# Weights in load order and modulation weights transposed, in a two-block transformer kernel

**Trace summary.** The page is one execution under the profiler, slowest core; times in us unless marked ns, Lnnn a source line. Parts: engine busy times, 40 slices in busy tenths (PEclk is TensorE's granted clock), DMA queues, the critical chain, the costliest instruction groups (busy, mean ns, idle before and its releaser), DMA issues.

```text
span 2517.8 us, 26413 instructions
## 1 busy us (share of the span) xinstructions
PE 2292.5 (91%) x10473; PEld 1862.7 (74%) x10473; DVE 1555.7 (62%) x1666; ACT 981.8 (39%) x970; POOL 43.5 (2%) x89
## 2 busy tenths in 40 slices
PE   6999988899999779898999788879699999999997
PEld 6767877677878558676888775567588888888886
DVE  5777657754775667757678636867844444444445
ACT  3343454333344433433434354332443343443441
POOL 0000000000000000000000001100000000000000
PEclk9999989899999889898999889979799999999999
DMA  7877727843887329636886601038555656656653
GB/s 237 306 247 244 251 102 258 291 165 125 279 301 240 115 100 337 219 133 243 279 309 224 211 29 68 0 126 323 196 191 189 195 184 191 193 183 191 192 183 117
DMA packets 247368, 501.56 MB, mean 199 GB/s; under 512 B 8624, under 2 KB 23744, under 8 KB 243824
## 3 DMA queue, kind: packets, MB, share of 16 engines
q1 hardware_dynamic: 247184, 500.24, 58.3%
q10 hardware_dynamic: 96, 0.10, 0.0%
HBM read 496.06 MB, written 4.24 MB: 199 GB/s over the span
## 4 chain that ended last, share of the span: by engine, by line
PE 83%; DVE 9%; ACT 3%; DMA 2%; issue 2%; SPq 0%; ACTq 0%; DVEq 0%
PE products L1894 72%; PE transposed L1944 2%; DMA raw<-in_w_in_a 1%; DVE mod_sum L1255 1%; DVE w_low L1234 1%; PE aside L2132 1%; PE transposed L2285 1%; ACT w_high L797 1%; PE aside L1922 1%; DVE h_weights_t L1765 1%; PE products L2273 1%; PE aside L2273 1%; PE transposed L1987 0%; PE transposed L2314 0%; DVE h_masked L1738 0%
## 5 line engine op out<-in xcount | busy, mean ns | idle before, releaser
L1234 DVE TENSOR_TENSOR w_low<-raw,w_high 128x2048 fp32r<-128x2048 f32 (+3 forms) x360 | 795.1, 2220 | 718.0 <-ACT w_high L797 717.0
L797 ACT ACTIVATE w_high<-raw 128x2048 fp32r<-128x2048 f32 (+3 forms) x360 | 667.7, 1859 | 1094.9 <-PE products L1894 760.6
L1894 PE MATMUL products<-w_high,x_high 128*128 128x512 f32 (+3 forms) x2352 | 920.4, 391 | 26.1 <-DVE w_low L1234 19.0
L1894 PE MATMUL products<-w_low,x_high 128*128 128x512 f32 (+3 forms) x2352 | 908.9, 386 | 0.0
L1894 PE MATMUL products<-w_high,x_low 128*128 128x512 f32 (+3 forms) x2352 | 908.4, 386 | 0.0
L1894 PEld LDWEIGHTS products<-w_high,x_high 128*128 128x128 f32 x2352 | 450.0, 191 | 129.0 <-issue 46.0
L1894 PEld LDWEIGHTS products<-w_high,x_low 128*128 128x128 f32 x2352 | 449.0, 191 | 85.6
L1894 PEld LDWEIGHTS products<-w_low,x_high 128*128 128x128 f32 x2352 | 449.9, 191 | 83.6 <-issue 1.4
L1255 DVE SCALAR_TENSOR_TENSOR mod_sum<-raw,cond_columns,mod_sum 128x512 f32<-128x512 f32 x360 | 270.9, 752 | 13.9 <-DMA raw<-in_w_mod 1.2
L1894 PE MATMUL products<-w_high,u_high 128*128 128x512 f32 x512 | 199.9, 390 | 0.0
L1894 PE MATMUL products<-w_high,u_low 128*128 128x512 f32 x512 | 199.3, 389 | 0.0
(11 more groups left out here) (335 smaller groups left out, 1453.7 us busy)
## 6 DMA issues: line engine op xcount, KB each, us to landing
raw<-in_w_mod SPq DMA_DIRECT2D x96, 1024.0 KB, 5.2
raw<-in_w_up SPq DMA_DIRECT2D x64, 1024.0 KB, 5.4
raw<-in_w_down SPq DMA_DIRECT2D x64, 1024.0 KB, 5.0
raw<-in_w_in_a SPq DMA_DIRECT2D x40, 1024.0 KB, 5.5
raw<-in_w_in SPq DMA_DIRECT2D x40, 1024.0 KB, 6.0
raw<-in_w_ple_gate SPq DMA_DIRECT2D x32, 1024.0 KB, 5.0
raw<-in_w_in_b SPq DMA_DIRECT2D x32, 1024.0 KB, 5.8
raw<-in_w_o_a SPq DMA_DIRECT2D x16, 1024.0 KB, 7.5
```

The source lines that it names most:

```text
L797: act.activation(m.hi[:, j, 0:st.kq, 0:st.width], m.raw[:, j, 0:st.kq, 0:st.width], ACT.Copy).then_inc(m.s_w_high, 1)
L1234: dve.tensor_tensor(m.lo[s], m.raw[s], m.hi[s].bitcast(F32), ALU.subtract).then_inc(m.s_raw_used, 1)
L1894: ins = pe.matmul(bank, x[:, x0 + kk, a], wt[(slice(None),) + w], start=first and kk == 0 and n == 0, stop=last and kk == st.kq - 1 and n ...
```

**Starting point.**

| what | value |
|---|---|
| time, median of three runs | 2514.79 us |
| the three runs | 2510.97, 2517.81, 2514.79 us |
| span of the profiled execution | 2517.8 us (its own time: 2517.81) |
| PE, DVE, ACT busy | 2292.5, 1555.7, 981.8 us |
| DMA, mean over the span | 199 GB/s |

**Reference program.**

```python
x = first_block(x, p, positions, w_in_a, w_o_a, ...)   # layers A and B, below
# layer A: proj = x @ w_in_a, an index score picks keys per query, softmax attention,
#          (o * silu(gate)) @ w_o; layer B: x @ w_kv, x @ w_in_b, stick-breaking attention
# after each: x = layer_norm(ALPHA * x + h); x = x + (p_i @ w_p) * sigmoid(x @ w_g)

cond = jax.nn.silu(c)                                  # [1, 2048]
mod = cond @ w_mod + b_mod                             # w_mod [2048, 12288]
shift_a, scale_a, gate_a, shift_m, scale_m, gate_m = split(mod, 6)
h = rmsnorm(x, pre_mix_g) * (1.0 + scale_a) + shift_a
proj = h @ w_in                                        # q_lat, kv_lat, hq, forget gates, ...
mix = concat([mla(...), hgrn2_bidir(...)]) @ w_out
x = x + gate_a * rmsnorm(mix, post_mix_g)
h = rmsnorm(x, pre_mlp_g) * (1.0 + scale_m) + shift_m
y = square(relu(h @ w_up)) @ w_down
x = x + gate_m * rmsnorm(y, post_mlp_g)
```

**Modification.** The weights are packed on the host, so that each quarter is one contiguous block in DRAM in the order in which it is loaded, with 8 KB for each partition instead of four pieces of 2 KB. x comes a second time, transposed (`x_t`), in four chunks that SP issues in turn with the quarters of the first unit; PE's transposes of x ahead of the first stage go, and ACT and DVE split `x_t` directly. The inputs of the per-layer embeddings come transposed as well (`p_t`), so PE's transposes of them and ACT's copy go, and `w_ple` is packed.

The modulation weights come transposed, as 96 tiles of 128 outputs by 2048. A tile is one load into the ring and one DVE operation (L1236 after), which multiplies it by `cond_row` (Silu of the condition, repeated over 128 partitions) and accumulates along the row into one column of `mod_columns`. Two tiles go with most units, after the differences of the quarters j = 1 and j = 3, in a_qkv to ple1, c_hq to c_hg, and in two units of each turn of mlp; a_idx, c_mla, uq, ukv, c_out and the first units of some stages have none. PE transposes `mod_columns` three times (after b_kvq, after c_mla, in mlp); DVE adds the bias three times, and ACT stores three times. The hardware loops of the stages are written out, but for mlp.

```diff
+    ("a_idx", 4, (0, 0, 0, 0), 4, 276), ("a_qkv", 6, (2, 2, 2, 2, 2, 2), 4, 512), ("a_gate", 4, (2, 2, 2, 2), 4, 512),
+    ("a_out", 4, (0, 2, 2, 2), 4, 512), ("ple0", 4, (0, 2, 2, 2), 4, 512),
...
+    ("c_mla", 2, (0, 0), 4, 416), ("uq", 1, (0,), 4, 384), ("ukv", 1, (0,), 2, 512),
+    ("c_out", 4, (0, 0, 0, 0), 4, 512), ("mlp", 32, (0, 2, 2, 0, 0, 0, 0, 0) * 4, 4, 512),
...
+MODS_FIRST, MODS_MIXER, MODS_LAST = 32, 80, 96
...
+def tile_at(st, u, j):
+    if st.mods[u] and j % 2:
+        return st.t0[u] + j // 2, quarter_at(st, u, j) + 1
+    return None
...
-    bring(m.const[:], d.consts, m.s_const_landed)
-    bring(m.crow[:], d.c.rearrange("o (k p) -> (o k) p", p=P), m.s_const_landed)
-    bring(m.res[:], d.x.rearrange(tokens, p=P), m.s_x_landed)
+    for j in range(4):
+        bring(m.x0t[:, 4 * j:4 * j + 4, :], d.x_t[:, 4 * j:4 * j + 4, :], m.s_xt_landed[j])
+        load_quarter(a_idx, 0, j, d.w["a_idx"][0, j])
...
+    bring(m.cond[:], rows(d.c, D), m.s_cond_landed)
+    bring(m.const[:], d.consts, m.s_const_landed)
...
     def x_rows():
-            sp.wait_ge(m.s_t_free[b], 26)
-        sp.wait_ge(m.s_mod_stored, 16 * 21)
+            sp.wait_ge(m.s_t_free[b], 21 - b)
+        sp.wait_ge(m.s_mod_stored, 48)
...
     for c in range(4):
-        high_columns(4 * c, 2)
-        high_unit("a_idx", 0, 0, [c])
+        act.wait_ge(m.s_xt_landed[c], 16)
+        act.activation(m.xh[:, 4 * c:4 * c + 4, :], m.x0t[:, 4 * c:4 * c + 4, :], ACT.Copy).then_inc(m.s_x_high_ready, 1)
+        high_unit("a_idx", 0, [c])
+    mod_bias(0, MODS_FIRST)
+    act.wait_ge(m.s_cond_landed, 16)
+    act.activation(m.cond[:], m.cond[:], ACT.Silu).then_inc(m.s_cond_ready, 1)
...
+            dve.tensor_tensor(m.lo[:, j, 0:n], m.raw[:, at % 4, 0:n], m.hi[:, j, 0:n].bitcast(F32), ALU.subtract).then_inc(m.s_raw_used, 1)
+            tile = tile_at(st, u, j)
+            if tile:
+                mod_tile(tile[0], tile[1], turn)
             if aside:
                 aside(j)
...
+        stt(w, w, 1.0, m.cond[:], ALU.mult, ALU.mult, accum_out=column).then_inc(m.s_raw_used, 1)
+
+    def mod_rows(part, first, last):
+        dve.wait_ge(m.s_mod_turned, part)
+        dve.wait_ge(m.s_brow_landed, 16 * part)
+        dve.wait_ge(m.s_mod_stored, 16 * part)
+        n = last - first
+        dve.tensor_tensor(m.modr[0:n, :], m.u[0:n, 0, 0:P], m.brow[0:n, :], ALU.add).then_inc(m.s_mod_row, 1)
...
-                pe.matmul(m.u[0:1, 0, :], m.ones[:, 0:1], m.acc[:], start=True, stop=True).then_inc(m.s_mod_summed, 1)
+    def mod_turn(first, last):
+        n = last - first
+        pe.transpose(m.u[0:n, 0, 0:P], m.modc[:, first:last], m.ident).then_inc(m.s_mod_turned, 1)
```

More of the change, by code:

```diff
@@ L81, in plan, with quarter_at @@
         nxt = STAGES[n + 1][0] if n + 1 < len(STAGES) else None
[L82 to L85, removed]
+        q0, t0 = [], []
+        for u in range(units):
+            q0.append(v)
+            t0.append(m)
+            v += 4 + mods[u]
+            m += mods[u]
+        out[name] = Stage(name=name, units=units, mods=mods, kq=kq, width=width, q0=q0, t0=t0, g0=g, s0=s, next=nxt)
         g += units
         s += 4 if units == 1 else units
+    assert m == MOD_TILES and out["mlp"].t0[0] == MODS_MIXER
     return out
 PLAN = plan()
[L94 to L101, removed]
+MLP_LOADS = 32 + 4
+def quarter_at(st, u, j):
+    return st.q0[u] + j + (j // 2 if st.mods[u] else 0)
+def tile_at(st, u, j):
+    if st.mods[u] and j % 2:
+        return st.t0[u] + j // 2, quarter_at(st, u, j) + 1
+    return None
 class Lane:
@@ L502, in memory, with gemm_turns @@
     return m
-def gemm_turns(lane, st, per, turn, tail, straight=False):
+def gemm_turns(st, turn, tail):
     n = st.units // 2
[L509 to L513, removed]
+    for i in range(n - 1):
+        turn(i)
     tail(n - 1)
@@ L537, in sync_program, with load_quarter, load_tile, load_unit @@
     lane = Lane(sp, m.s_pe_step)
-    def load(st, v, src):
-        for j in range(4):
[L542 to L574, removed]
+    def load_quarter(st, u, j, src, turn=0):
+        at = quarter_at(st, u, j)
+        sp.wait_ge(m.s_raw_used, at + MLP_LOADS * turn + 1)
+        sp.dma_start(m.raw[:, at % 4, 0:st.kq * st.width], src).then_inc(m.s_landed[at % 4], 16)
+    def load_tile(at, src, turn=0):
+        sp.wait_ge(m.s_raw_used, at + MLP_LOADS * turn + 1)
+        sp.dma_start(m.raw[:, at % 4, :], src).then_inc(m.s_landed[at % 4], 16)
+    def load_unit(name, u):
+        st = PLAN[name]
+        for j in range(4):
+            load_quarter(st, u, j, d.w[name][u, j])
+            tile = tile_at(st, u, j)
+            if tile:
+                load_tile(tile[1], d.w_mod[tile[0]])
     def gemm(name, before_tail=None, next_too=True):
@@ L587, in tail @@
                 before_tail()
[L588 to L590 removed]
+            load_unit(name, 2 * i + 1)
             if next_too:
[L592 to L600 removed]
+                load_unit(st.next, 0)
+        gemm_turns(st, turn, tail)
     def bring(tile, src, s):
@@ L1622, in normed @@
             if c < len(left):
[L1623 removed]
+                low_unit(following, 0, [left[c]])
             low_columns(4 * c, 2)
```

427 lines of the change are left out of this document (205 added, 222 removed).

**Predicted.** PE bounds the kernel, with 83% of the work that ended last. Savings of 24.5 + 9.8 + 14.0 - 1.0 + 6.7 = 54.0 take 2517.8 to 2463.8, or 2461 on the median's scale; range 2444 to 2482.

**Outcome.** New time over old: 0.9766, so faster.

The changed kernel takes 2456.11 us (median of 4 runs, 2455.04 to 2458.36) against 2514.98 (4 runs, 2510.97 to 2517.81): the ratio is 0.9766, 95% interval 0.9753 to 0.978. That is 58.9 us less; 54 were forecast. The two profiled executions have spans of 2517.8 and 2456.3, so 61.5 lie between them. The other 0.6 are how far the two profiled executions stood above their medians, 2.83 before and 2.25 after.

What follows compares the result with a forecast made beforehand.

Steps and rivals of the forecast that it cites:

- Part 1: Start of the kernel: loads in turn, no transposes or modulation; second stage begins at 63.4 against 87.91, saves 24.5.
- Rival B: Start held by the angles, cond or the Sin; unit 1 begins at about 37: 12 less saved, 2473; chance 0.09.
- Part 2: Index stage a_qkv: modulation pieces and queued loads go, three late handovers of 1.47 come; 145.1 against 154.9, saves 9.8.
- rival A: The modulation tile takes two passes on DVE, 4.77; index-stage handovers cost 11.3 instead of 4.4: 2468; chance 0.11.
- Part 3: Sums over partitions on PE after every second unit go: twelve at 1.17 each, saves 14.0.
- The 1.0 for the transposes: Three PE transposes replace the sums, two on PE's path: 1.0 taken back for both.
- Part 4: Ends of six stages: modulation adds go, 3.2, and the POOL and DVE collision after c_out, 3.47; saves 6.7.
- The adds: DVE's adds of modulation rows at six ends of stages: 0.53 each, 3.2 saved.
- Rival C: DVE becomes what PE waits for; slower than before from 7.0 us a tile, about 2693 at four passes; chance 0.03.
- Rival D: New load order doesn't matter; tiles with late loads delay differences and eat the sums' gain: 2475; chance 0.05.

Runs made afterwards that it cites:

- the first run: One extra DVE operation of the same size ahead of each of the 80 modulation tiles outside mlp, on the changed kernel: 2476.22 us (one execution).
- the repeat: The changed kernel once more, with nothing changed, beside some of the follow-up kernels: 2455.5 us (5 runs, 2454.08 to 2457.23).
- the 2-KB run: Each weight quarter stored as four separate pieces, 2 KB per partition, all else as in the changed kernel: 2453.21 us, 0.9761 of before.

**Why the prediction was right.**

**Part 1** was right in its mechanism and 3.7 short. The working took 13.15 for each unit of a_idx, from a unit of before that began after a wait, with a slow first quarter. Units that follow one another take 12.1 to 12.2; over three units that is 3.0. Unit 1 came 0.75 sooner than worked out. The two prices that stood behind it held: the first product at 8.82 for 8.2, the angles and Sin behind the last difference at 16.98 to 20.5. Rival B, a start held by the angles, is out: PE waits 0.7 for them.

**Part 2** came out at its number, 145.0 for 145.1, with three waits of 1.3 where 1.47 was put; that it met the tenth is luck, as the waits sum to 3.9 and not 4.4. But its price for a slower tile, and with it rival A, was wrong. A tile of 4.7 costs 17.6 in a_qkv (the first run), not 7, since the hold between DVE and POOL and the clock come on top; had the tile taken two passes, the time would by that run have been near 2476 and not 2468. It didn't: the sentence on halved throughput that the prediction takes from the Trainium skill ("Vector Engine (DVE) Microarchitecture Reference", "Points that are easy to get wrong") is not borne out by the 2.284 of this tile, which accumulates from two f32 operands in SBUF and takes no longer than the difference of the same size with its 2.29.

**Part 3** was right to a tenth: 44.70 to 43.52 for two units, twelve times. The loops that are written out now have no share in it: c_hq and c_hi have one pair each and had no loop on PE before, and behind them the same 1.17 goes as between the pairs of b_kvq. The 1.0 for the transposes was too much; between b_kvq and b_gate, where one stands, 1.02 went in place of 1.17.

**Part 4** had the right collision behind c_out (4.2 measured, 4.0 put), but mlp's first quarter gives 0.9 of it back. The adds came out at the 0.53 put where nothing else moves, 0.51 at the ends of a_out and b_out, and the part was short at the others: the six ends sum to 9.3. Not all of that is the change's. The step from a_gate's last unit to a_out varied between 67.5 and 69.5 over the traces of these versions, that from b_gate to b_out between 90.5 and 93.7, and none of the edits touches either.

What the sum left out: 1.5 in a_gate and b_gate, where quarters waited for ACT behind modulation loads, and 2.2 that the first quarters of stages gave back. Of the second, mlp's 0.9 belong to the change, as shown above. The rest is scatter of the clock: ple0's first quarter took 6.9 in some of these traces and 8.4 in others, ple1's 7.0 or 8.5, with the same code; in ple1 the granted clock of its first 4 us was 0.81 where it took 7.02 (the repeat) and 0.50 where it took 8.43. It may well be why executions of one kernel lie 3 us apart. On the scale of the profiled executions the sum gave 2463.8 and the span is 2456.3. The 7.5 between them are part 1's 3.7, part 4's 2.6, these 1.5, the transposes' 0.8 and 1.1 of small ones, less the 2.2. On that of the medians 4.9 are left, for the 2.0 and the 0.6 told with the result: the working took the span of before for a time.

**Rival C** came out near its bound: at 6.9 per tile the kernel is 15 above the kernel before, where 7.0 was worked out as the point of no gain. Its accounting by tile was too simple, so that this is in part luck, since the lead of DVE's differences pays first and the index stage more than its share. **Rival D** is refuted by the 43.52 in all those stages and by the 2-KB run: loads that land up to 1 us later cost nothing.

**What to carry to other kernels.**

Where one engine is the bound, price a change by the places at which that engine waits, and take the duration of a step from a row in the state that the step will be in: a unit that follows another is not the unit that comes after a wait. Ahead of a move onto DVE, look at what POOL does just behind: a short copy on the path of the bound can be held for the whole of a long operation, and to start that operation 0.7 later can be worth 1.3 each time. A stage start that follows an idle stretch has the lower clock in it, and work that nobody reads can buy it back, if no loop elsewhere pays for it.

**What was not expected of the hardware.**

- POOL's 0.19 copy takes 2.20 beside a DVE operation on two SBUF operands, and DVE's 128x2 product takes 1.90 to 3.63 beside a POOL one.
- DVE's multiplication with accumulation over 128x2048 in f32 takes 2.284, and 0.082 to read the sum.
- The first quarter of a stage takes between 6.9 and 8.5 with unchanged code, by when the granted clock rises from 0.50; mlp's takes 6.35 when PE is kept busy ahead of it.
- PE stood still for 2.8 and 3.9 us at a loop's jump back, with three transfers on the instruction queue, in the kernels with 25 and 28 matmuls more ahead of the loop; it didn't without them.
